# First feed-forward on the unnormalised residual, with the norm's factor applied after the products

## The edit

The tiles that the feed-forward reads become the residual times the norm's weights, written by ScalarE ahead of each square, without the factor. The norm's sum over partitions on TensorE moves behind the first product. VectorE multiplies each gate and each up product by the factor as it leaves its bank (into `sil` and `actT`), ScalarE takes the silu in SBUF, and VectorE multiplies the two in place. All of the first 28 adaLN units now stand singly behind the first 28 feed-forward units, two in a pair; the ring's order is changed to match.

```diff
-STREAM = [("in1", 17), ("out1", 8), ("ada", 8), ("ffn1", 2 * FT + 20), ("pleproj", 2), ("down1", 24),
+STREAM = [("in1", 17), ("out1", 8), ("ffn1", 2 * FT + 28), ("pleproj", 2), ("down1", 24),
...
                     if source:
                         source(eng, k)
+                    if folded:
+                        eng.activation(dst(k), src(k), ACT.Copy, scale=g(k)).then_inc(scaled, 1)
                     eng.activation(sqr[:, k, 0:n], src(k), ACT.Square).then_inc(squared, 1)
...
+            if folded:
+                return dict(act=act, pool=pool), pe, lambda eng: eng.wait_ge(rooted, r + 1)
             return dict(act=act, pe=pe, dve=dve, **(dict(pool=pool) if pooled else {}))
...
-            return UNIT0["ada"] + n if n < 8 else UNIT0["ffn1"] + 3 * (n - 8) + 2 if n < 28 else UNIT0[f"ada{n // 4}"] + n % 4
+            return UNIT0["ffn1"] + 2 * n + 1 if n < 28 else UNIT0[f"ada{n // 4}"] + n % 4
...
         def norm_ffn():
-            def after(eng):
-                eng.wait_ge(cond, 1)
-                ada_units(eng, 0, 8)
-
-            def rows(eng):
-                ada_row(eng, 0)
-                ada_row(eng, 1)
-
-            return norm(lambda k: xT[:, k, :], lambda k: hT[:, k, 0:S], lambda k: col("ffn_g", k), source=added(),
-                        after_sum=after, late_rows=rows)
+            parts, sums, rooted = norm(lambda k: xT[:, k, :], lambda k: hT[:, k, 0:S], lambda k: col("ffn_g", k),
+                                       source=added(), folded=True)
+            folds.append((sums, rooted))
+            return parts
 
         @joined
         def ffn1():
-            multiplied, silued = sem("f1_multiplied"), sem("f1_silued")
+            rescaled, upped, multiplied, silued = (sem("f1_" + x) for x in ("rescaled", "upped", "multiplied", "silued"))
             u0 = UNIT0["ffn1"]
             ready = normed()
+            sums, rooted = folds[-1]
 
             def unit(p, half):
-                return u0 + 2 * p + half + min(p, 20)
+                return u0 + 2 * p + half + min(2 * p + half, 28)
+
+            out_added = added()
 
             def pe(eng, steps):
+                out_added(eng, 4)
                 for p in range(FT):
-                    for half, read in ((0, silued), (1, multiplied)):
+                    for half, read in ((0, rescaled), (1, upped)):
                         def use(slot, j, i):
                             if p >= 2:
                                 eng.wait_ge(read, p - 1)
                             return product(eng, slot, lambda k: hT[:, k, 0:S], ps[2 * (p % 2) + half], ready)
                         per_unit(eng, unit(p, half), 1, use)
-                    if p < 20:
-                        ada_units(eng, 8 + p, 1)
+                        if p == half == 0:
+                            sums(eng, steps)
+                            eng.wait_ge(cond, 1)
+                        if p < 14:
+                            ada_units(eng, 2 * p + half, 1)
                     if p == 2:
                         ctx_sum(eng)
 
             def act(eng, steps):
                 for p in range(FT):
-                    eng.wait_ge(units_done, unit(p, 0) + 1)
-                    if p >= 2:
-                        eng.wait_ge(multiplied, p - 1)
-                    eng.activation(sil[:, p % 2, :], ps[2 * (p % 2)], ACT.Silu).then_inc(silued, 1)
+                    eng.wait_ge(rescaled, p + 1)
+                    eng.activation(sil[:, p % 2, :], sil[:, p % 2, :], ACT.Silu).then_inc(silued, 1)
                     if p == 0:
                         ctx_squares(eng)
                     if p == 4:
                         eng.wait_ge(ctx_varied, 1)
                         eng.activation(rstdc2, rstdc2, ACT.Sqrt).then_inc(ctx_rooted, 1)
-                    if p % 4 == 0 and p:
-                        ada_row(eng, 1 + p // 4)
+                    if p % 2 == 0 and 2 <= p <= 14:
+                        ada_row(eng, p // 2 - 1)
 
             def dve(eng, steps):
+                rooted(eng)
                 for p in range(FT):
+                    g = sil[:, p % 2, :]
+                    eng.wait_ge(units_done, unit(p, 0) + 1)
+                    if p >= 2:
+                        eng.wait_ge(multiplied, p - 1)
+                    eng.tensor_tensor(g, ps[2 * (p % 2)], rstd, ALU.mult).then_inc(rescaled, 1)
                     eng.wait_ge(units_done, unit(p, 1) + 1)
+                    eng.tensor_tensor(actT[:, p, :], ps[2 * (p % 2) + 1], rstd, ALU.mult).then_inc(upped, 1)
+                    eng.wait_ge(upped, p + 1)
                     eng.wait_ge(silued, p + 1)
-                    eng.tensor_tensor(actT[:, p, :], sil[:, p % 2, :], ps[2 * (p % 2) + 1], ALU.mult).then_inc(multiplied, 1)
+                    eng.tensor_tensor(actT[:, p, :], actT[:, p, :], g, ALU.mult).then_inc(multiplied, 1)
```

More of the change, by code:

```diff
@@ L345, in norm @@
         def norm(src, dst, g, n=S, shift=None, source=None, pooled=True, before_sum=None, after_sum=None,
-                 rows=None, late_rows=None, columns=None):
+                 rows=None, late_rows=None, columns=None, folded=False):
             squared, added, summed, rooted, scaled, shifted = norm_sems
@@ L1181, in out1 @@
             return dict(act=lambda eng, steps: ada_start(eng), **parts)
+        folds = []
         r2 = base.remainder()
@@ L2521, in layout @@
     ada = g["ada_w_2"][0].reshape(4, 2, P, 12, 512).transpose(3, 0, 2, 1, 4).reshape(48, P, 8, P)
[L2522 to L2525, removed]
+    units["ffn1"] = np.concatenate([np.stack([units["ffn1"][0:28], ada[0:28]], axis=1).reshape(-1, P, 8, P),
+                                    units["ffn1"][28:]])
     for b in range(7, 12):
```

## What the kernel has to compute

```python
def rms_norm(x, g):
    y = x32 * lax.rsqrt(jnp.mean(x32 * x32, axis=-1, keepdims=True) + EPS)
    return (y * g.astype(jnp.float32)).astype(x.dtype)
...
        x = x + jnp.concatenate([y_nsa, y_conv, y_gla], axis=-1) @ w_out[i]
        h = rms_norm(x, ffn_norm_g[i])
        x = x + (jax.nn.silu(h @ ffn_w_gate[i]) * (h @ ffn_w_up[i])) @ ffn_w_down[i]
        gate = jax.nn.sigmoid(rms_norm(x, ple_norm_g[i]) @ ple_w_gate[i])
        x = x + (p[i] @ ple_w_proj[i]) * gate
...
        # second block, needs x only from the next line on
        mod_x = jax.nn.silu(c) @ ada_w[l] + ada_b[l]
        mod_c = jax.nn.silu(c_ctx) @ ada_w[l] + ada_b[l]
```

## Baseline

| | |
|---|---|
| time, median of 3 runs | 2073.1 us (2072.68 to 2073.56) |
| profiled execution: its own time, and its span | 2067.97 us, 2066.2 us |
| TensorE matmul busy | 1928.8 us, 93% of the span |
| VectorE busy | 754.6 us, 37% |
| ScalarE busy | 466.3 us, 23% |
| share of TensorE in the chain that ended last | 86% |
| products of weights, line 329 | 2272 passes, 957.8 us |
| granted TensorE clock, mean | 0.967 of full |
| output projection's end, first feed-forward | about 371 us and 386 us after the start |

### One profiled run, no edit

One profiled execution on the slowest core, in us unless ns is written; L12 is line 12 of the kernel. 1 busy time (PEld: TensorE's weight loads), 2 busy tenths in 40 slices (PEclk: granted clock), 3 DMA queues, 4 the chain that ended last, 5 costly groups with the idle time before them and its releaser, 6 DMA issues.

```text
span 2066.2 us, 33756 instructions
## 1 busy us (share of the span) xinstructions
PE 1928.8 (93%) x13906; PEld 1029.1 (50%) x13906; DVE 754.6 (37%) x1493; ACT 466.3 (23%) x984; POOL 226.7 (11%) x283
## 2 busy tenths in 40 slices
PE   7999999899999999996999976988888999999997
PEld 3455774444444444443455435888843444444443
DVE  1551440100000000031222455766642798889001
ACT  3022561200000000013211343444332122221001
POOL 0140111000000000001000007455301000000000
PEclk9999799999999999997999978999999999999999
DMA  6322002423333222235311000000011222222222
GB/s 250 113 72 92 1 1 81 143 92 115 110 111 112 92 77 86 87 106 184 145 51 61 31 2 17 5 5 4 5 64 64 71 81 71 81 71 81 73 89 92
DMA packets 43860, 159.65 MB, mean 77 GB/s; under 512 B 5017, under 2 KB 5673, under 8 KB 42713
## 3 DMA queue, kind: packets, MB, share of 16 engines
q1 hardware_dynamic: 37440, 133.19, 19.1%
q10 hardware_dynamic: 6296, 24.63, 3.2%
HBM read 153.06 MB, written 6.31 MB: 77 GB/s over the span
## 4 chain that ended last, share of the span: by engine, by line
PE 86%; DVE 5%; ACT 4%; issue 2%; DMA 1%; POOL 1%; ACTq 0%; DVEq 0%; POOLq 0%; SPq 0%
PE psum L329 46%; PE psum L1148 20%; PE psum L1818 2%; PE psum L1822 2%; PE psum L942 1%; PE psum L1603 1%; DVE mem L1977 1%; PE psum L542 1%; PE psum L923 1%; DMA mem<-in_units 1%; PE psum L910 1%; PE psum L1098 1%; PE psum L397 1%; PE psum L585 1%; PE psum L1267 1%
## 5 line engine op out<-in xcount | busy, mean ns | idle before, releaser
L329 PE MATMUL psum<-mem 128*128 128x512 f32 (+1 forms) x2272 | 957.8, 582 | 14.7 <-ACT mem L378 8.1
L329 PEld LDWEIGHTS psum<-mem 128*128 128x128 f32 x2272 | 429.3, 190 | 523.9 <-issue 514.3
L1148 PE MATMUL psum<-mem 128*128 128x512 f32 x960 | 417.4, 596 | 4.1 <-DVE mem L2297 2.6
L1148 PEld LDWEIGHTS psum<-mem 128*128 128x128 f32 x960 | 182.3, 190 | 238.2 <-issue 230.7
L2378 DVE SCALAR_TENSOR_TENSOR mem<-mem 128x512 f32<-128x512 f32 x352 | 235.1, 748 | 0.0
L383 POOL TENSOR_TENSOR mem<-mem 128x512 f32<-128x512 f32 x30 | 38.1, 1269 | 1135.0 <-ACT mem L367 1134.6
L1241 DVE TENSOR_TENSOR mem<-mem,psum 128x512 f32<-128x512 f32 x22 | 15.2, 690 | 312.3 <-PE psum L329 312.3
L367 ACT ACTIVATE mem<-mem 128x512 f32<-128x512 f32 x56 | 33.7, 626 | 393.0 <-DVE mem L1163 197.6
L1818 PE MATMUL psum<-mem 64*64 64x64 f32 x1920 | 75.7, 222 | 15.5 <-DVE mem L2005 5.9
L1163 DVE TENSOR_TENSOR mem<-mem,psum 128x512 f32 x16 | 11.0, 688 | 215.2 <-PE psum L1148 215.2
L1228 ACT ACTIVATE mem<-psum 128x512 f32<-128x512 f32 x22 | 13.2, 599 | 296.8 <-PE psum L329 296.8
(11 more groups left out here) (294 smaller groups left out, 1748.0 us busy)
## 6 DMA issues: line engine op xcount, KB each, us to landing
mem<-in_units SPq DMA_DIRECT2D x248, 512.0 KB, 3.3
mem<-in_cw ACTq DMA_DIRECT2D x2, 2048.0 KB, 16.7
mem<-in_wn ACTq DMA_DIRECT2D x1, 2048.0 KB, 9.2
bias_tiles<-bias_scratch ACTq DMA_DIRECT2D x1, 2048.0 KB
mem<-bias_tiles ACTq DMA_DIRECT2D x1, 2048.0 KB, 10.0
mem<-in_xT ACTq DMA_DIRECT2D x1, 2048.0 KB, 9.2
x_scratch<-mem ACTq DMA_DIRECT2D x1, 2048.0 KB, 8.6
mem<-in_dft ACTq DMA_DIRECT2D x1, 2048.0 KB, 14.0
```

The source lines that it names most:

```text
L329: last = pe.matmul(dst, ring[:, slot, k, :], rhs(k), start=(k == 0), stop=(k == 7))
L1148: last = eng.matmul(ps[m % 4], ring[:, slot, k - 8 * part, :], rhs(k), start=(k == 0), stop=(k == ktiles - 1))
```

## Expected

TensorE was taken to bound the kernel. From the projection's end to the first pair's end, 13.7 + 1.7 + 6.3 = 21.7 us would replace 30.6, saving 8.9: 2064.3 us, range 2061.8 to 2066.5.

## Timing with the edit

New time over old: 0.9968, so close to no change.

The changed kernel takes 2066.5 us (median of 17 runs, 2060.5 to 2076.3), the kernel before 2073.6 us (17 runs, 2065.2 to 2081.3). The medians differ by 7.05 us. The ratio is 0.9968, with a 95% interval of 0.9954 to 0.9982: by the ratio 6.6 us are saved, 3.7 to 9.5 by the interval. Single runs of one kernel spread over 15 us, so one trace's total says little. The profiled execution of after, with 2070.6 us, is even longer than the profiled one of before (2068.0 us). What can be compared between single traces is a stretch between two fixed points of TensorE's program.

A forecast was written before the change was run, and what follows sets the result against it.

The forecast's parts named there:

- the projection's end to the first pair's end costs 30.6 us in the kernel before: Around the norm before the feed-forward: from 371.54 to 402.13 us, the only disturbed stretch, 30.6 us in the kernel before.
- A range of 2.5 us below the forecast and 2.2 us above it: Whole kernel: predicted 2064.3 us, range 2061.8 to 2066.5; chance of faster by over 0.2% 0.94.
- The new cost of that part is 21.7 us, and after it nothing waits: Same work after the change: two products 13.7 us, norm's sum 1.7, eight adaLN units 6.3, with the ring easily fed.
- The scaled copy of the last tile makes nothing wait: First feed-forward product: ScalarE's copy of about 0.6 us ends near 373.2; TensorE reaches that tile some 6 us after 371.5.
- Three passes of VectorE a pair fit behind the products: Feed-forward pairs: VectorE goes from one pass of 0.69 us to three, 2.1 in 15.3 us.
- The norm's factor was expected some 5 us before a bank is wanted again: Norm ahead of the feed-forward: the root is there some 5 us before the bank is wanted.
- Twice as many interruptions of the products may lower the clock: Feed-forward pairs: passes take 0.85 instead of 0.43 us, 30 such cost 13 us, giving 2077 us; chance of slower 0.03.

## Afterwards

### Why the prediction was off, and what the runs showed

The main cause of the gain is that TensorE no longer waits between the output projection and the first feed-forward, and no longer runs slow behind the waits. In the kernel before it was idle for 6.3 of the 30.6 us from the projection's end to the end of the first pair of products, at a mean clock of 0.83; in the changed kernel it is never idle there and the clock is full. From the projection's end to the embedding projection (the stretch, in what follows) the kernel before took 338.0 and 336.0 us in two traces, the changed kernel 329.1 us in both. The forecast was 2064.3 us, 8.9 us saved, with a range of 2061.8 to 2066.5 us. Measured were 2066.51 us, a hundredth above the range, and a saving of 7.05 us by the medians (6.6 by the ratio, 3.7 to 9.5); in a second set of runs it was 6.9 us by the medians (7.7 by the ratio, 2.9 to 12.6). The direction and the mechanism were right, one term was too large, and the range was too narrow. The intervals still hold the forecast's 8.9 us, so that the saving was smaller is shown by the second trace of the kernel before and not by the times.

- **The step that failed: the projection's end to the first pair's end costs 30.6 us in the kernel before.** This term was mis-sized. It was taken from one trace as if it repeated. In a second trace of the same kernel it was 402.10 - 373.54 = 28.6 us: the weights of the burst of eight adaLN units landed somewhat sooner, and the first pair behind them took 15.15 us instead of 16.42. The mean granted clock in that pair was 0.92 in the second trace and 0.85 in the first, so the share of slow passes differs between executions. The Trainium skill says in "TensorE: Matmul & The Clock Gate", Part 1, that the number of slow matmuls at a kernel's start varies from run to run of the same kernel. Behind a gap in the middle of this kernel the two traces agree with it: 15.15 and 16.42 us for the same 32 passes. The stretch's saving is thus 6.9 to 8.9 us, and the forecast took the top of it. With the 28.6 us the forecast's own sum gives 6.9 us and 2066.2 us. Which of the two traces is the usual one is open.
- **A range of 2.5 us below the forecast and 2.2 us above it: too narrow.** The base, 2073.1 us, was the median of three runs that lay within 0.9 us; in 17 runs the same kernel spread from 2065.2 to 2081.3 us with a median of 2073.6, 0.5 us higher. That is a part of the 2.2 us by which the forecast was low. (The sums of the forecast were rounded by a tenth: 2073.1 less 8.9 is 2064.2.) Outside the stretch, eight traces of kernels with the same TensorE work there took 1728 to 1749 us.
- **The new cost of that part is 21.7 us, and after it nothing waits: right.** It is 16.3 us to the end of the first pair with one adaLN unit in it; seven more units at 0.78 us make 21.8. TensorE was busy at full clock for the whole 16.3 us and for the 312.8 us behind them.
- **The scaled copy of the last tile makes nothing wait: right,** though one took 0.72 us and not 0.6: the last tile was ready some 1.8 us behind the projection's last pass, and the product reaches it 6 us in.
- **Three passes of VectorE a pair fit behind the products: right.** Each took 0.69 us, and VectorE still idled 128 and 144 us for TensorE ahead of its gate and up passes. The norm's factor was expected some 5 us before a bank is wanted again; it was ready at 389.3 us, and the third pair, which wants the bank, began at 410.1.
- **Twice as many interruptions of the products may lower the clock: did not happen.** The clock was 1.00 from 388 to 500 us with an adaLN unit behind every product.
- **The two halves of the change, the fold (products on the unnormalised residual) and the single adaLN units: their gains don't add.** The forecast took the waits for weights and the norm's root away at once and gave neither a price of its own. With the burst of eight adaLN units put back behind the norm's sum and the fold kept, the kernel took 2073.3 us (0.9994 of before, 0.998 to 1.0009): the eight units still waited for weights, because the ring's four slots for weights were full while the product ran, and the DMA engines moved nothing in its last 3.3 us. With single units and no fold it took 2074.1 us (0.9991, 0.9971 to 1.0011; in another set 2076.7 us): TensorE idled 4.4 us for the norm, and the next product then took 10.0 us instead of 7.0. In the stretch these two kernels took 337.9 and 336.9 us, little or nothing less than before. Only the two halves together gave the 329.1 us, with TensorE fed and at full clock.
- **What of it is clock:** with that idle time filled by six extra matmuls, still without the fold, the product took 7.04 us, the stretch 334.4 us instead of 336.9, and the kernel 2067.9 us (0.9974 of before, 0.9956 to 0.9992). So the slow passes behind an idle time have a price of their own, 2.5 us in the stretch. The fold with single units is 5.3 us better still in the stretch (329.1), since the product takes the place of the extra matmuls and the waiting. By the times of the whole kernels (2066.5 and 2067.9 us) the two can't be told apart.

Open is whether the changed kernel loses a few us elsewhere. Outside the stretch its traces took 1739.7 and 1733.8 us, those of before 1728.2 and 1735.5. TensorE was idle there for 133.5 us in both traces of the changed kernel and for 131.0 and 131.5 us in those of before, which speaks for a loss of some 2 us, but in the four traces of the other kernels it was 127.8 to 129.7 us, one of them with the fold; neither a loss nor none is shown.

### What to carry to other kernels

In this kernel short pieces of work with large weights could not fill a gap beyond what the ring already held. Put them singly between long products, and let the gap be filled by work that needs nothing from it. Here removing a wait of TensorE was worth the wait and the slow passes behind it, so look at the granted clock after a gap, and expect little from half a remedy that leaves another gap in the same place. Before narrowing a range to a few us, look at the same stretch in more than one trace: a term that contains waits for DMA and a changing clock does not repeat, while one that is all TensorE at full clock repeated to 0.01 us here.

### What the hardware showed that was not expected

Six matmuls for nothing made a kernel faster: 2067.9 against 2074.1 us for the same kernel without them, of which 2.5 us were found in the part that the matmuls touch. Idle periods of 0.71 and 3.70 us, with two passes (one float32 matmul) between, were enough for the following 16 passes to take 9.82 and 10.00 us in two traces, against 7.03 us; the granted clock in them was 0.72 and 0.71 of 2.4 GHz on average, so a little over half of the time at 1.2 GHz.

In the old burst of the kernel before, the last adaLN units and the product behind them started 1.24 to 1.29 us apart, at 381.98, 383.25, 384.54 and 385.78 us, the last three after waits of 0.19, 0.21 and 0.16 us for their weights. A unit's own passes took 1.08 us each time at the lower clock, against 0.49 us in the four units ahead, so weights and clock both came close to setting the pace. From 380 to 384 us the DMA engines were 99% busy and moved 380 GB/s. The Trainium skill, in "DMA: Bandwidth & Descriptors", Specifications, puts the ceiling of the fabric at 435 GB/s; from it I estimate 1.2 us for a unit of 512 KB at best. The trace agrees: 380 GB/s and 1.24 us both stay within it.

Kernels whose TensorE work outside the stretch is the same differed by up to 20.5 us there from trace to trace, and in the runs the longer ones had the lower mean clock: of the changed kernel's first 17, the fastest (2060.5 us) had 0.970 and the slowest (2076.3 us) 0.962.
